# Projection fused with norm and rotation, gathers by chunk in sample attention, row copies moved into the first feed-forward

**Trace summary.** The page is one execution under the profiler, slowest core; times in us unless marked ns, Lnnn a source line. Parts: engine busy times, 40 slices in busy tenths (PEclk is TensorE's granted clock), DMA queues, the critical chain, the costliest instruction groups (busy, mean ns, idle before and its releaser), DMA issues. The chain is left out here.

```text
span 4701.4 us, 61482 instructions
## 1 busy us (share of the span) xinstructions
PE 3680.1 (78%) x23400; PEld 3257.2 (69%) x23400; DVE 1594.0 (34%) x2971; ACT 899.3 (19%) x2152; POOL 1465.8 (31%) x1049
## 2 busy tenths in 40 slices
PE   2999644545289999995962779999956489999998
PEld 2999644544179999995852755665523289999997
DVE  4000353343533232233014435565622323232323
ACT  2000032011421010012001234454422211010002
POOL 2333231000053333335313013444420154333333
PEclk6999876566589999997985868999976689999999
DMA  3222257111311111111786131000013211111111
GB/s 117 94 91 76 102 155 259 55 41 54 122 44 43 48 41 50 41 45 67 274 284 197 64 69 24 18 15 14 1 47 104 80 41 44 43 45 46 41 48 57
DMA packets 335912, 364.51 MB, mean 78 GB/s; under 512 B 90145, under 2 KB 308450, under 8 KB 331190
## 3 DMA queue, kind: packets, MB, share of 16 engines
q1 hardware_dynamic: 301974, 225.90, 15.8%
q10 hardware_dynamic: 21616, 74.02, 4.8%
q0 software_dynamic: 12080, 61.28, 3.7%
HBM read 298.60 MB, written 116.87 MB: 88 GB/s over the span
## 5 line engine op out<-in xcount | busy, mean ns | idle before, releaser
L562 PE MATMUL ffn_ps<-ffn_x_hi,ffn_w_hi 128*128 128x384 f32 (+1 forms) x2112 | 687.7, 326 | 17.3 <-DVE ffn_x_lo L235 17.3
L562 PE MATMUL ffn_ps<-ffn_x_lo,ffn_w_hi 128*128 128x384 f32 (+1 forms) x2112 | 683.8, 324 | 0.0
L562 PE MATMUL ffn_ps<-ffn_x_hi,ffn_w_lo 128*128 128x384 f32 (+1 forms) x2112 | 682.8, 323 | 0.0
L407 POOL TENSOR_TENSOR ffn_w_hi<-ffn_w,ffn_zero 128x1024 fp32r<-128x1024 f32 (+2 forms) x152 | 253.9, 1671 | 918.2 <-PE ffn_ps L562 910.3
L2369 POOL TENSOR_TENSOR nsa_p_p<-nsa_p_p,nsa_p_w 128x63 f32<-128x63 f32 (+8 forms) x384 | 299.9, 809 | 510.5 <-DVE nsa_p_w L2325 499.1
L562 PEld LDWEIGHTS ffn_ps<-ffn_x_hi,ffn_w_hi 128*128 128x128 f32 x2112 | 398.4, 189 | 19.9 <-issue 18.8
L562 PEld LDWEIGHTS ffn_ps<-ffn_x_lo,ffn_w_hi 128*128 128x128 f32 x2112 | 398.6, 189 | 0.0
L562 PEld LDWEIGHTS ffn_ps<-ffn_x_hi,ffn_w_lo 128*128 128x128 f32 x2112 | 398.4, 189 | 0.0
L562 PE MATMUL ffn_ps<-ffn_h_hi,ffn_w_hi 128*128 128x384 f32 (+1 forms) x1056 | 347.2, 329 | 16.8 <-DVEq L630 16.8
L562 PE MATMUL ffn_ps<-ffn_h_hi,ffn_w_lo 128*128 128x384 f32 (+1 forms) x1056 | 345.9, 328 | 0.0
L562 PE MATMUL ffn_ps<-ffn_h_lo,ffn_w_hi 128*128 128x384 f32 (+1 forms) x1056 | 345.9, 328 | 0.0
(11 more groups left out here) (512 smaller groups left out, 6741.3 us busy)
## 6 DMA issues: line engine op xcount, KB each, us to landing
out<-in_cache_a_kv ACTq DMA_DIRECT2D x8, 4088.0 KB
ffn_w<-in_w_ffn_gate SPq DMA_DIRECT2D x44, 512.0 KB, 3.9
ffn_w<-in_w_ffn_up SPq DMA_DIRECT2D x44, 512.0 KB, 3.9
z_ab<-ab_in_o SPq DMA_DIRECT2D x90, 218.0 KB, 2.0
ab_in_w<-in_w_in_ab POOLq DMA_DIRECT2D x10, 1744.0 KB, 8.3
dil_s_kv<-in_cache_a_kv SPq DMA_DIRECT2D x16, 1024.0 KB, 36.6
nsa_s_kv<-in_cache_c_sel_kv SPq DMA_DIRECT2D x128, 128.0 KB, 2.0
dil_s_qb<-qk_ab POOLq DMA_DIRECT2D x24, 512.0 KB, 4.9
```

The costliest lines, as they stand in the source:

```text
L407: g.tensor_tensor(hi, raw, zero.to_broadcast([P, kc * P]), ALU.subtract)
L562: last = nc.tensor.matmul(bank(q)[:, 0:n], x[:, slot, k], y[:, k, c:c + n], start=(k == 0 and m == 0), stop=(k == kc - 1 and m == 2))
```

**Starting point.**

| what | value |
|---|---|
| time, median of 3 runs | 4717.05 us (4695.78 to 4719.74) |
| the profiled execution, its time and span | 4703.0 us, 4701.4 us |
| PE, PEld, DVE, ACT, POOL busy | 78%, 69%, 34%, 19%, 31% |
| mean granted TensorE clock | 0.855 |
| first products of the first projection, until 550 us | 2160 in 440 us, PE busy 431.17 us |
| POOL's split of a chunk in the second projection | 6.31 + 8.1 us |
| landing of that projection's weight loads, least, median, longest | 7.8, 8.2, 48.2 us |
| landing of a feed-forward weight load of 512 KB, median | 3.9 us |
| first feed-forward, 1400 to 2180 us: PE busy | 98% |
| DMA in 1400 to 2100 us, and in 2360 to 2470 us | 45 GB/s, 279 GB/s |
| start of sample attention, start of the stage behind it | about 3470 us, about 3724 us |

**Computes.**

```python
hn_s = rms_norm(hs, norm_g[layer, 0])
...
z = hn @ w_in                                  # ab_project
return (rope(grp(qa), pos), rope(grp(ka), pos), grp(va), ...)
...
z = hn @ w_in                                  # c_project
kv_sel = jnp.stack([rope(kv[:, :, 1, 0], pos), kv[:, :, 1, 1]], axis=2)
return q, rope(q, pos), kv_cmp, kv_sel, kv_win, gates
...
ext = jnp.concatenate([buf.astype(new.dtype), new], axis=1)
bufs.append(ext[:, T:])                        # kept rows of a cache, shifted
...
p_cmp = masked_softmax(ein('bqhgd,bnhd->bqhgn', q, kc) * scale, mc)
imp = slc_importance(jnp.sum(p_cmp, axis=3), n_slc)
val, idx = lax.top_k(imp, min(N_SEL, n_slc))
o_sel = ein('bqhgk,bqhkd->bqhgd', masked_softmax(ein('bqhgd,bqhkd->bqhgk', q_rot, ks) * scale, ms), vs)
o_win = ein('bqhgn,bnhd->bqhgd', masked_softmax(ein('bqhgd,bnhd->bqhgn', q_rot, kw) * scale, mw), vw)
o = gates[..., 0:1] * o_cmp + gates[..., 1:2] * o_sel + gates[..., 2:3] * o_win
```

**Change tried.**

`norm_stream`, `project` and `rope` become one stage, `mix_in_stream`: GpSimd loads and splits the first weights before its part of the norm, TensorE runs 11 and 5 chunks of at most 408 columns, ScalarE copies plain columns out, VectorE rotates from the accumulators with one table, and columns wanted only rotated are not stored plain. The copies of kept rows become 40, two per step of the first feed-forward, issued by ScalarE. In sample attention the selected keys come by an indirect gather from GpSimd, 16 rows to a partition, the compressed branch is done for all pairs at once, and the scores of a pair are issued before the mixing of the pair ahead of it. The gates of the mLSTM read only the rows that exist.

```diff
-def norm_stream(nc, tag, res, ssq, gain, ident, ones, hi, lo, put, put_done):
-
+def mix_in_stream(nc, tag, res, ssq, gain, ident, ones, w, chunks, tables, put, put_done, puts):
...
+    BANKS, SHIFT, SLOTS = 8, 4, 2
+    RO, RR = 5, 3
...
+            @block.gpsimd
+            def _(pool):
+                def load(c):
+                    at, n, _, _ = chunks[c]
+                    pool.dma_start(wt[:, :, 0:n], w_v[:, :, at:at + n]).then_inc(w_loaded, 16)
+
+                def split(c):
+                    j, n = c % SLOTS, chunks[c][1]
+                    pool.wait_ge(w_loaded, 16 * (c + 1))
+                    if c >= SLOTS:
+                        pool.wait_ge(summed, TILES * (c - SLOTS + 1))
+                    nc.gpsimd.tensor_tensor(w_hi[:, j, :, 0:n], wt[:, :, 0:n], zero[:].unsqueeze(1).to_broadcast([P, KD, n]), ALU.subtract)
+                    nc.gpsimd.drain()
+                    nc.gpsimd.tensor_tensor(w_lo[:, j, :, 0:n], wt[:, :, 0:n], w_hi[:, j, :, 0:n].bitcast(F32), ALU.subtract)
+                    nc.gpsimd.drain().then_inc(w_split, 1)
+
+                load(0)
+                nc.gpsimd.memset(zero[:], 0.0)
+                nc.gpsimd.drain()
+                split(0)
+                load(1)
+                norm.on_pool(pool)
+                for c in range(1, len(chunks)):
+                    split(c)
+                    if c + 1 < len(chunks):
+                        load(c + 1)
 
             @block.tensor
             def _(pe):
                 norm.on_pe(pe)
+                for q, (c, t) in enumerate(tiles):
+                    j, n, m = c % SLOTS, chunks[c][1], count(t)
+                    if t == 0:
+                        pe.wait_ge(w_split, c + 1)
+                    if c == 0 and t % 3 == 0:
+                        norm.wait_x(pe, t // 3)
+                    if q >= BANKS:
+                        if plain[q - BANKS]:
+                            pe.wait_ge(copied, n_plain[q - BANKS])
+                        if turned[q - BANKS]:
+                            pe.wait_ge(rotated, n_turned[q - BANKS])
+                    for k in range(KD):
+                        for a, (x, y) in enumerate(((x_hi, w_hi), (x_hi, w_lo), (x_lo, w_hi))):
+                            last = nc.tensor.matmul(ps[0:m, bank_of(q), 0:n], x[:, k, t * P:t * P + m], y[:, j, k, 0:n],
+                                                    start=(k == 0 and a == 0), stop=(k == KD - 1 and a == 2))
+                    last.then_inc(summed, 1)
+
+            def norm_over(eng):
+                eng.wait_ge(norm.lo_pool, NG * KD // 2)
+                eng.wait_ge(norm.lo_dve, NG * KD // 2)
 
             @block.scalar
             def _(act):
                 norm.on_act(act)
+                norm_over(act)
+                for q, (c, t) in enumerate(tiles):
+                    if plain[q]:
+                        e, n, m = n_plain[q] - 1, chunks[c][1], count(t)
+                        act.wait_ge(summed, q + 1)
+                        if e >= RO:
+                            act.wait_ge(o_stored[e % RO], 16 * (e // RO))
+                        nc.scalar.activation(o[0:m, e % RO, 0:n], ps[0:m, bank_of(q), 0:n], ACT.Copy).then_inc(copied, 1)
...
+                norm_over(dve)
+                dve.wait_ge(tab_in, 16)
+                for q, (c, t) in enumerate(tiles):
+                    if turned[q]:
+                        e, m = n_turned[q] - 1, count(t)
+                        j = e % RR
+                        dve.wait_ge(summed, q + 1)
+                        if plain[q]:
+                            dve.wait_ge(copied, n_plain[q])
+                        if e >= RR:
+                            dve.wait_ge(r_stored[j], 16 * sum(len(chunks[tiles[p][0]][3]) for p in range(q) if turned[p] and (n_turned[p] - 1) % RR == j))
+                        h0 = 0
+                        for at, h, _ in chunks[c][3]:
+                            x = ps[0:m, bank_of(q), at:at + h * DA].rearrange("p (h d) -> p h d", d=DA)
+                            spread = lambda a: tab[0:m, t, a].unsqueeze(1).to_broadcast([m, h, DA])
+                            v.tensor_tensor(r[0:m, j, h0:h0 + h], x, spread(0), ALU.mult)
+                            v.tensor_tensor(u[0:m, h0:h0 + h], x, spread(1), ALU.mult)
+                            h0 += h
+                        v.drain()
+                        for a in range(2):
+                            to, other = (slice(b * HALF, (b + 1) * HALF) for b in (a, 1 - a))
+                            last = v.tensor_tensor(r[0:m, j, 0:h0, to], r[0:m, j, 0:h0, to], u[0:m, 0:h0, other], ALU.add)
+                        v.drain().then_inc(rotated, 1)
 
...
+                sp.dma_start(tab[:], tables).then_inc(tab_in, 16)
+                sp.dma_start(put, res).then_inc(put_done, 16)
+                for q, (c, t) in enumerate(tiles):
+                    at, n, to, turns = chunks[c]
+                    m = count(t)
+                    row = slice(t * P, t * P + m)
+                    if plain[q]:
+                        e = n_plain[q] - 1
+                        sp.wait_ge(copied, e + 1)
+                        sp.dma_start(to[row, at:at + n], o[0:m, e % RO, 0:n]).then_inc(o_stored[e % RO], 16)
+                    if turned[q]:
+                        e, h0 = n_turned[q] - 1, 0
+                        sp.wait_ge(rotated, e + 1)
+                        for _, h, dst in turns:
+                            sp.dma_start(dst[row], r[0:m, e % RR, h0:h0 + h].rearrange("p h d -> p (h d)")).then_inc(r_stored[e % RR], 16)
+                            h0 += h
...
-def rope(nc, tag, z, segs, cos, sin, out):
...
                 norm.on_act(act)
                 for i, (f0, nf) in enumerate(PARTS):
                     for f in range(nf):
+                        for dst, src in kept_rows[2 * (f0 + f):2 * (f0 + f + 1)]:
+                            act.dma_start(dst, src).then_inc(kept, 16)
                         for g, (c, n) in enumerate(GROUPS):
                             q = (first_tile(i) + 2 * f) * NG + g
                             act.wait_ge(summed, q + 1)
...
-def nsa_sample(nc, tag, z, qk, sel_pool, pages, win, KC, VC, gates, wslc, gsum, forced, new_mask, win_mask, ident, out):
+def nsa_sample(nc, tag, z, qk, sel_chunks, idx, win, KC, VC, gates, wslc, gsum, forced, new_mask, win_mask, ident, out):
...
-                with sp.Fori(0, PAIRS // 2) as i:
-                    for j in range(2):
-                        u = 2 * i + j
-                        sp.wait_ge(pair_done, u + 1)
-                        for b in range(2):
-                            sp.dma_start(kv[:, j, NP:STEPS, b], win[bass.ds(2 * u + b, 1)].rearrange("o (a p) c -> p (o a) c", p=P)).then_inc(loaded[j], 16)
-                            with sp.Fori(0, NP) as a:
-                                page = sp.value_load(pages[0:1, bass.ds((2 * u + b) * NP + a, 1)], min_val=0, max_val=sel_pool.shape[0] - 1)
-                                sp.dma_start(kv[:, j, bass.ds(a, 1), b].rearrange("p a c -> p (a c)"),
-                                             sel_pool[bass.ds(page, 1)].rearrange("o p c -> p (o c)")).then_inc(loaded[j], 16)
...
+            def _(pool):
+                for u in range(PAIRS):
+                    if u >= 2:
+                        pool.wait_ge(p_used, TURNS * (u - 1))
+                    for b in range(2):
+                        nc.gpsimd.indirect_dma_start(out=kv[:, u % 2, b], out_offset=None, in_=sel_chunks,
+                                                     in_offset=bass.IndirectOffsetOnAxis(ap=idx[:, 2 * u + b:2 * u + b + 1], axis=0)).then_inc(kv_loaded[u % 2], 16)
...
+                def all_scores(u):
+                    pe.wait_ge(kv_loaded[u % 2], 32 * (u // 2 + 1))
+                    pe.wait_ge(win_loaded[u % 2], 32 * (u // 2 + 1))
+                    keys(u, 0)
+                    for m in range(TWO):
+                        if m + 1 < TWO:
+                            keys(u, m + 1)
+                        scores(u, m)
+
...
+                all_scores(0)
+                for u in range(1, PAIRS):
+                    all_scores(u)
+                    mix(u - 1)
+                mix(PAIRS - 1)
...
+                per = SBLK // STRIDE
+                for k in range(per):
+                    v.tensor_copy(xm[:].rearrange("p u (n k) -> p u n k", k=per)[:, :, :, k], x1[:, :, 0:NSLC - 1])
...
+                    for g in range(NG):
+                        t = u * NG + g
+                        dve.wait_ge(k_scored, u * TWO + (g + 1) * HALF // 2)
+                        if g < NG - 1:
+                            to = ss[:, j, g * 512:(g + 1) * 512]
+                            v.tensor_tensor(to.rearrange("p (r c) -> p r c", c=P), psS[:, t % 2].rearrange("p (r c) -> p r c", c=P),
+                                            xm[:, u].unsqueeze(1).to_broadcast([P, HALF, P]), ALU.add)
+                        else:
...
-        N_C, TURN = 460, 2
```

(143 more changed lines are left out.)

414 lines of the change are left out of this document (192 added, 222 removed).

**Estimate beforehand.** The kernel was taken as a chain of barriered stages, time being saved where TensorE idles at a closed boundary: 95 + 118 + 90 - 10, about 293 us off 4717. Predicted 4424 us, range 4360 to 4500.

**After the run.** Run time went down by 6.2%.

The kernel takes 4421.43 us (median of 4, 4409.78 to 4426.28) against 4715.51 us before; the ratio is 0.938, with a 95% interval of 0.9348 to 0.9413. It is 294 us faster, and the profiled spans differ by as much: 4701.4 less 4408.2 is 293.2 us.

The account below looks back on a forecast made before the run.

Parts of the forecast that it names:

- 95 us less at the first projection: First projection: products start near 97, end near 525, dilated stage near 547; 95 us less.
- 118 at the second: Second projection: compression begins its products near 2438 instead of 2556.03; 118 us less.
- 90 in sample attention: Sample attention: about 165 us in place of 254, with gathers by chunk and reordered scores; 90 us less.
- 10 more in the first feed-forward: First feed-forward: copies compete with weight loads; 10 us charged in all.
- a start of the products near 97: First projection: first weights load and split before normalization ends, so products start near 97 instead of 109.62.
- the rotation and the backlog of copies: Second projection: without the rotation and copies delaying stores and compression weights, compression starts near 2438; no separate size given.
- starting about 22 us earlier: Second projection: an earlier start of about 22 us, counted within the 118 us less.
- the danger named beside it: First feed-forward: copies stretch weight loads to 48.2 us; 20 steps wait about 27 each, 540 us, near 4950; slower 0.03.
- The estimate of 20 us: First feed-forward: 20 us of slack per weight load, against 12 us for a pair of copies.
- The waits of pairs 2 and 3 for their gathers: Sample attention: with two buffers, pairs 2 and 3 still wait for gathers; no separate size given.
- the scores of one pair now precede the mixing of the one before: Sample attention: scores issued ahead of the previous pair's mixing, counted within the 90 us less; no separate size given.

**Why the prediction was right.**

The forecast was 4424 us, as 95 us less at the first projection, 118 at the second, 90 in sample attention and 10 more in the first feed-forward; 4421 was measured, 294 less than before. The terms came out at 95.0, 111.2 and 81.3 us less, and 3.1 less in place of 10 more. Errors of 7 and 9 us, and 3 in prompt attention, one way, and of 13 and 6 the other (the second feed-forward and the output projection ahead of it took 5.8 us less, for no part of the change) cancel, so the closeness of the sum to 3 us is luck. The terms of the two projections follow from the mechanism that was forecast; that of sample attention is partly luck, as told below.

The main cause of the gain, and its largest part, is that the rotation no longer is a stage with barriers on either side, in which TensorE does nothing. With that stage alone put back, the kernel took 4548.37 us, 127 of the 294 us, and TensorE's idle time at the two borders rose from 20.57 and 43.35 us to 94.19 and 104.50, 135 us in all. The other large part is sample attention, 81.3 us.

First projection. The forecast named a start of the products near 97, an end near 525 and dilated attention near 547. They came at 96.46, 526.4 and 547.30: 13 us from the earlier start, 6 from shorter products and 76 at the border. This went well because each of the three numbers stood in the trace: the wait for the split weights (41.13 us before the first product), the products' own length (436 us, under a granted clock of 1.00 from 110 to 550 us, the upper level of 2.4 GHz), and the 96.38 us of idle time behind them. Whether VectorE has room is a matter of one division. In the changed kernel a multiplication of 384 columns out of the accumulators took 0.56 us and one half of the addition 0.36, so two of each are under 2 us, in a tile of about 4.

Second projection. Of the 118 us forecast, 22 were to come from the start and so 96 from the rotation and the backlog of copies. These 96 came, as 88.0 us at the border and 9.0 in the products. But the step "starting about 22 us earlier" was mis-sized: from the norm to the first product it took 51.8 us before and 37.6 after, 14.2 less. The first weight load, moved ahead, now goes out together with the store of 4224 KB of stream rows; GpSimd waited from 2083.61 to 2102.17 for it, where such a load had landed in about 8 us. GpSimd's half of the norm stands behind the split of these weights, and VectorE waited 21.03 us for that half. That the store is what delays the load is not shown: no run moved it. The first projection, which has the same wait (17.90 us), started 13.2 us earlier, as forecast for it; so it is the 22 that did not fit.

The copies of kept rows. The forecast had them delay stores and the compression weights. Put back into the second projection of the changed kernel they cost 69 us: stores of z landed after up to 67.9 us, the output slots stayed full, and the products took 232.8 us in place of 181.9; only 23 us came from the late compression weights. In the kernel before they seem to have cost less: this stretch lost 111.2 us, of which the rotation is 61.2 (what its stage cost when put back) and the earlier start 14.2, which leaves about 36 by subtraction; the copies were not moved by themselves there. A likely reason, not shown, is that the rotation stage hid part of the backlog and that six output slots stood where now there are five and three. So the two parts of the change belong together: with the copies left where they were, the changed kernel gives back 69 us.

First feed-forward. The charge of 10 us was too high and the danger named beside it, that the copies stretch every weight load and the time ends near 4950 us, did not come. TensorE's waits in this stage are those of before, 8.4 and 8.2 us, and the longest weight load took 13.7 us, inside the estimated 20 of slack. The stage took 787.7 us with the copies, and 790.8 (the kernel before) and 790.7 (the copies put back) without them. The estimate of 20 us held: with eight copies to a step, the first 21 to 26 us of a late load cost TensorE nothing. It is the pairing that keeps the loads inside the slack: with eight copies to a step in place of two, a load took up to 57.8 us, TensorE waited 73.7 us for split weights and the kernel took 4501.46 us. The packets moved in this stage tell the two kinds of traffic apart (packets, MB, share of 16 engines; q10 carries the copies and q1 the weights):

```profile
q10 hardware_dynamic: 1536, 48.01, 17.6%
q1 hardware_dynamic: 65703, 33.04, 14.7%
```

A packet of the copies is 31 KB (48.01 MB over 1536), one of the weights 0.5 KB. The Trainium skill, page "DMA: Bandwidth & Descriptors", section "Queues, rings and completion order", has each DMA engine take turns between queues by packets, each of several descriptors; that small loads then wait behind large copies agrees with the 57.8 us, though no run here shows the turns themselves, nor that a packet of the page is what the profile counts as one.

Sample attention. The stage ended 81.3 us sooner, 9 less than forecast. The waits of pairs 2 and 3 for their gathers were foreseen and came at 16.68 and 16.43 us. Two steps were off. The small loads of queries and new keys had ended a wait of 7.1 us and now end one of 22.0, since the gathers are issued beside them: with page loads in place of the gathers this wait was 5.9 us. And "the scores of one pair now precede the mixing of the one before" was counted on the side of the gain. It is a loss: with each pair mixed right after its own scores the kernel took 4392.2 us, and the stretch 213.7 us in place of 243.2. Against the 324.5 us before, 213.7 is 110.8 less: the rest of the change gained more than the 90 forecast, and the term came within 9 us because this larger gain and the loss offset each other. With two buffers, the scores of a pair hold back the release of the buffer ahead of them, and the load of the pair after next stands open; the wait that the order hides is only about 3 us a pair. With page loads in place of gathers the same edit was worth 103 us of the stretch. With each pair mixed right after its own scores, the gather is worth 69 us of the stretch against page loads that put 16 KB into each of 8 partitions.

Which part of the change made the 110.8 us stays open: the gather against the loads of the kernel before, 128 partitions to a page, was not measured by itself, and neither was the compressed branch done for all pairs at once, nor the exponentials, one of 2080 columns to a pair before and pieces of 512 and 544 now. The traces of the kernels before and after say that the gather is not all of it. TensorE's waits for keys fell from 54.8 to 33.1 us, those for exponentials from 26.7 us to none, those in the compressed branch from 26.1 to 6.3. (With each pair mixed right after its own scores, the waits for keys are gone and 12.3 us of waits for exponentials are back.) And about as many products (1544 and 1547) took 164.1 us of busy time before and 128.2 after, at a granted clock of 0.68 and 0.77.

The Trainium skill, page "DMA: Bandwidth & Descriptors", section "Why a DMA increments its semaphore by 16 and not by 1", says that a load is split over the largest number of DMA engines, at most 16, that divides the slowest dimension of its source and of its destination. By that a load into 8 partitions would use at most 8, an estimate; no run here counts engines.

**What to carry to other kernels.**

Look at a tuned kernel's barriers first: a stage in which the bottleneck engine does nothing is worth most of its length (here 76 of 96 us at the first border) if another engine can do the work out of the accumulators, and that length can be read before anything is built. Background copies belong where loads have measured slack, in bursts shorter than that slack; two per step cost nothing that shows here and eight cost 80 us. With two buffers, do not put the next item's first half ahead of this item's second half unless the latency that this hides exceeds the load that it exposes.

**What was not expected.**

An order of work meant to overlap cost 29.5 us in its stage, and 103 us with slower loads. The copies cost 69 us in the fused projection, more than twice the 30 that the two traces had led me to expect, so a cost read in one kernel does not carry over to its successor. And in both projections a weight load put ahead of the norm took about 18 us in place of 8, beside a store of 4224 KB that starts at the same moment.
